# Expert rows gathered in four groups of two ring slots, and ScalarE forms the weights

## The edit

The rings keep eight slots each, but a group is two slots, and there are four groups in place of two. A pass has 64 groups and the 30 mix steps stand behind the dots of the even ones, so a step still comes once in four slots. GpSimd issues two u and two v in turn. VectorE's product with the gates goes; in its place ScalarE does one scaled copy of one column for each slot, and waits for its own result ahead of the diagonal.

```diff
-RING_G = 4
-RING = 2 * RING_G
+RING_G = 2
+RING = 8
+GROUPS = RING // RING_G
...
             plan.append(("weigh", n, i))
 
-            late = not (left and left[0][0].startswith("norm"))
+            turn = left[:1] if i % 2 == 0 else []
+            late = not (turn and turn[0][0].startswith("norm"))
             if not late:
                 plan.append(("rows of v", n, i))
-            do(left[:1], n + 1)
-            left = left[1:]
+            do(turn, n + 1)
+            left = left[len(turn):]
             if late:
                 plan.append(("rows of v", n, i))
...
             def weigh(n, i):          # ScalarE
-                m, g = HALVES * n + i, i % 2
-                a.wait_ge(weights_done, m + 1)
-                if m >= 2:
-                    a.wait_ge(v_used, RING_G * (m - 1))
-                for s in range(g * RING_G, (g + 1) * RING_G):
+                m, g = HALVES * n + i, i % GROUPS
+                a.wait_ge(gelu_done, m + 1)
+                a.wait_ge(gates_ready, 2 * n + i // (HALVES // 2) + 1)
+                for j in range(RING_G):
+                    s, k = g * RING_G + j, RING_G * i + j
+                    a.activation(weights[:, s:s + 1], acts[:, s:s + 1], ACT.Copy, scale=gates[:, n % NB, k:k + 1]).then_inc(weights_done, 1)
+                if m >= GROUPS:
+                    a.wait_ge(v_used, RING_G * (m - GROUPS + 1))
+                for j in range(RING_G):
+                    s = g * RING_G + j
+                    a.wait_ge(weights_done, RING_G * m + j + 1)
                     a.activation(diag[:, s, :], ident, ACT.Copy, scale=weights[:, s:s + 1]).then_inc(diag_ready, 1)
...
-            def weigh(n, i):          # VectorE
-                m, g, b = HALVES * n + i, i % 2, n % NB
-                ss = slice(g * RING_G, (g + 1) * RING_G)
-                v.wait_ge(gelu_done, m + 1)
-                if m >= 2:
-                    v.wait_ge(diag_ready, RING_G * (m - 1))
-                v.tensor_tensor(weights[:, ss], acts[:, ss], gates[:, b, i * RING_G:(i + 1) * RING_G], ALU.mult)\
-                    .then_inc(weights_done, 1)
```

More of the change, by code:

```diff
@@ L127, in plan_steps @@
     mix = [["norm 0", "rows 0"]] + project + s5 + attention + search
-    assert len(mix) <= HALVES
+    assert 2 * len(mix) <= HALVES
     plan = []
@@ L466, in take_dots @@
             def take_dots(n, i):
-                m, g = HALVES * n + i, i % 2
+                m, g = HALVES * n + i, i % GROUPS
                 a.wait_ge(dots_done, RING_G * (m + 1))
-                if m >= 2:
-                    a.wait_ge(weights_done, m - 1)
                 a.activation(acts[:, g * RING_G:(g + 1) * RING_G], dots[:, g * RING_G:(g + 1) * RING_G],
@@ L856, in take_dots @@
             def take_dots(n, i):
-                m, g, b = HALVES * n + i, i % 2, n % NB
+                m, g, b = HALVES * n + i, i % GROUPS, n % NB
                 for j in range(RING_G):
                     s = g * RING_G + j
-                    v.wait_ge(u_in[s], 16 * (m // 2 + 1))
+                    v.wait_ge(u_in[s], 16 * (m // GROUPS + 1))
                     if m or j:
                         v.wait_ge(dots_done, RING_G * m + j)
-                    if m >= 2 and j == 0:
-                        v.wait_ge(gelu_done, m - 1)
+                    if m >= GROUPS and j == 0:
+                        v.wait_ge(gelu_done, m - GROUPS + 1)
                     v.tensor_tensor_reduce(junk[:, :], ring_u[:, s, :], h[:, b, :], 1.0, 0.0, ALU.mult, ALU.add,
                                            dots[:, s:s + 1]).then_inc(dots_done, 1)
-            def weigh(n, i):
-                m, g, b = HALVES * n + i, i % 2, n % NB
-                ss = slice(g * RING_G, (g + 1) * RING_G)
-                v.wait_ge(gelu_done, m + 1)
-                if m >= 2:
-                    v.wait_ge(diag_ready, RING_G * (m - 1))
-                v.tensor_tensor(weights[:, ss], acts[:, ss], gates[:, b, i * RING_G:(i + 1) * RING_G], ALU.mult)\
-                    .then_inc(weights_done, 1)
             def gathered(n, i):
@@ L884, in _ @@
                   "out": out_rows, "score": score, "pairs": pairs, "ids": find_ids, "dots": take_dots,
-                  "weigh": weigh, "gathered": gathered})
+                  "gathered": gathered})
         @block.tensor
@@ L1108, in add_rows @@
                     s = g * RING_G + j
-                    pe.wait_ge(v_in[s], 16 * (m // 2 + 1))
+                    pe.wait_ge(v_in[s], 16 * (m // GROUPS + 1))
                     pe.wait_ge(diag_ready, RING_G * m + j + 1)
```

## The program it belongs to

```python
def peer(h, wq, keys, u_tab, v_tab):
    ...
        q = (xc @ wq).reshape(c, PEER_HEADS, 2, PEER_QDIM // 2)
        sc = jnp.einsum('thpd,hpkd->thpk', q, keys, preferred_element_type=jnp.float32)
        top_v, top_i = lax.top_k(sc, PEER_TOPK)
        ...
        ids = jnp.take_along_axis(cand_id, best_pos, axis=-1)
        gate = jax.nn.softmax(best_v, axis=-1)
        ug = u_tab[ids]
        act = jax.nn.gelu(jnp.einsum('td,thkd->thk', xc, ug, preferred_element_type=jnp.float32)) * gate
        vg = v_tab[ids]
        return jnp.einsum('thk,thkd->td', act.astype(vg.dtype), vg)
...
    for layer in range(DEPTH):
        h = rms_norm(x, norm_mix[layer])
        ...
        x = x + mixed @ w_out[layer]
        x = x + peer(rms_norm(x, norm_ffn[layer]), peer_wq[layer], peer_keys[layer],
                     peer_u[layer], peer_v[layer])
```

## Where the time went without the edit

| | before |
|---|---|
| median of 3 runs | 1836.35 us (1835.11 to 1844.07) |
| profiled execution, its own time | 1842.02 us |
| span of the profile | 1839.1 us |
| PE busy | 1493.1 us (81%) |
| DVE busy | 1157.0 us (63%) |
| ACT busy | 389.9 us (21%) |
| POOL busy | 1082.8 us (59%) |
| DMA moved | 649.87 MB, mean 353 GB/s |
| chain that ended last | PE 41%, DVE 32%, DMA 13%, issue 8%, POOL 4%, ACT 2% |

### Its profile

The page is one execution under the profiler, slowest core; times in us unless marked ns, Lnnn a source line. Parts: engine busy times, 40 slices in busy tenths (PEclk is TensorE's granted clock), DMA queues, the critical chain, the costliest instruction groups (busy, mean ns, idle before and its releaser), DMA issues.

```text
span 1839.1 us, 15963 instructions
## 1 busy us (share of the span) xinstructions
PE 1493.1 (81%) x4780; PEld 799.9 (43%) x4780; DVE 1157.0 (63%) x2646; ACT 389.9 (21%) x991; POOL 1082.8 (59%) x1028
## 2 busy tenths in 40 slices
PE   6758379889898589889998579879998778777777
PEld 3546235445474234445464234445455433232332
DVE  6644954867469943877468933876648965445453
ACT  2221012233221121233221111233221121111111
POOL 0000345767666655777666655666766667777774
PEclk9768789989998889988999889999998988999889
DMA  7415589989999999999999999999999989999997
GB/s 307 160 35 207 204 359 380 399 297 363 373 401 408 340 418 409 405 369 385 374 401 408 336 415 351 395 340 331 374 376 405 369 301 410 409 409 409 407 388 307
DMA packets 179053, 649.87 MB, mean 353 GB/s; under 512 B 17783, under 2 KB 19319, under 8 KB 174105
## 3 DMA queue, kind: packets, MB, share of 16 engines
q0 software_dynamic: 147456, 536.94, 76.0%
q1 hardware_dynamic: 31512, 111.92, 15.7%
HBM read 644.07 MB, written 4.72 MB: 353 GB/s over the span
## 4 chain that ended last, share of the span: by engine, by line
PE 41%; DVE 32%; DMA 13%; issue 8%; POOL 4%; ACT 2%; DVEq 0%; SPq 0%; POOLq 0%
PE ps L1112 21%; DVE junk L865 12%; DMA ring_u<-table_u,ids 11%; PE ps L934 8%; PE ps L1069 3%; POOL ring_v L1143 2%; PE ps L1082 2%; DMA ring_v<-table_v,ids 1%; PE ps L999 1%; POOL ring_u L1138 1%; DVE W L690 1%; DVE W L842 1%; DVE W L844 1%; DVE W L845 1%; PE ps L1009 1%
## 5 line engine op out<-in xcount | busy, mean ns | idle before, releaser
L1112 PE MATMUL ps<-ring_v,diag 128*128 128x512 f32 x2048 | 982.4, 636 | 229.2 <-ACT diag L480 227.6
L865 DVE CUSTOM_DVE_ANT_0 junk<-ring_u,h 128x1024 bf16<-128x1024 f32 x512 | 627.4, 1225 | 268.1 <-DMA ring_u<-table_u,ids 212.5
L1138 POOL DMA_INDIRECT ring_u<-table_u,ids x512 | 536.1, 1047 | 387.7 <-DVE ids L849 204.9
L1143 POOL DMA_INDIRECT ring_v<-table_v,ids x512 | 546.5, 1067 | 352.2 <-PE ps L1112 269.9
L1112 PEld LDWEIGHTS ps<-ring_v,diag 128*128 128x128 f32 x2048 | 412.0, 205 | 761.4 <-issue 751.6
L471 ACT ACTIVATE acts<-dots 128x4 f32<-128x4 f32 x128 | 26.3, 205 | 998.6 <-DVE dots L865 998.6
L480 ACT ACTIVATE diag<-cst,weights 128x128 f32<-128x128 f32 x512 | 163.5, 390 | 39.2 <-DVE weights L874 39.0
L934 PE MATMUL ps<-W,hT 128*128 128x384 f32 (+2 forms) x384 | 142.9, 531 | 4.0 <-DVE hT L576 2.6
L1082 PE MATMUL ps<-hT,W 128*128 128x128 f32 x1024 | 117.7, 276 | 2.7 <-DVE hT L576 2.6
L1082 PEld LDWEIGHTS ps<-hT,W 128*128 128x128 f32 x1024 | 116.0, 192 | 3.8 <-DVE hT L576 3.8
L934 PEld LDWEIGHTS ps<-W,hT 128*128 128x128 f32 x384 | 73.7, 193 | 72.3 <-issue 36.9
(11 more groups left out here) (247 smaller groups left out, 1050.4 us busy)
## 6 DMA issues: line engine op xcount, KB each, us to landing
W<-w_in SPq DMA_DIRECT2D x32, 1282.0 KB, 15.2
W<-peer_wq SPq DMA_DIRECT2D x16, 2048.0 KB, 21.0
W<-w_out SPq DMA_DIRECT2D x4, 4096.0 KB, 19.5
ring_u<-table_u,ids POOLq DMA_INDIRECT x512, 7.8
ring_v<-table_v,ids POOLq DMA_INDIRECT x512, 7.7
W<-keys_t SPq DMA_DIRECT2D x4, 1024.0 KB, 8.3
zkv<-gain_mix SPq DMA_DIRECT2D x4, 512.0 KB, 16.0
toep<-ring_u SPq DMA_DIRECT2D x1, 2048.0 KB, 7.4
```

What stands on the lines that cost most here:

```text
L865: v.tensor_tensor_reduce(junk[:, :], ring_u[:, s, :], h[:, b, :], 1.0, 0.0, ALU.mult, ALU.add, dots[:, s:s + 1]).then_inc(dots_done, 1)
L1112: mm = pe.matmul(ps[:, c, :], diag[:, s, :], ring_v[:, s, c * 512:(c + 1) * 512], start=False, stop=False, skip_group_check=True)
L1138: gp.indirect_dma_start(ring_u[:, k % RING, :], None, table_u, bass.IndirectOffsetOnAxis(ap=ids[:, b, k:k + 1], axis=0)).then_inc(u_in[k % ...
L1143: gp.indirect_dma_start(ring_v[:, k % RING, :], None, table_v, bass.IndirectOffsetOnAxis(ap=ids[:, b, k:k + 1], axis=0)).then_inc(v_in[k % ...
```

## Timing with the edit

| | before | after |
|---|---|---|
| median | 1837.55 us (4 runs) | 1968.27 us (1966.06 to 1970.78, 4 runs) |
| profiled execution, its span | 1842.02 us, 1839.1 us | 1966.06 us, 1964.2 us |
| PE, DVE busy | 1493.1, 1157.0 us | 1499.6, 1137.6 us |
| ACT, POOL busy | 389.9, 1082.8 us | 528.7, 1068.8 us |
| DMA moved, mean | 649.87 MB, 353 GB/s | 649.93 MB, 331 GB/s |

What follows compares the result with a forecast made beforehand. The prediction took GpSimd to pace the last pass and serial hand-overs between TensorE and VectorE the three mixed passes. It summed 1836 + 57 (steps' loss) - 25 (VectorE's saving) = 1868 us, between 1800 and 1920.

Steps and rivals of the forecast that it cites:

- The last pass would stay as it is: Last pass: GpSimd sets the pace, gathers and bytes are unaltered, so about 340 us at the end stay.
- VectorE's step and its wait for the gelu: VectorE, mixed passes: no longer waiting out the gelu saves about 0.5 us a group over some 50 groups, 25 us.
- ScalarE's 130 us more: ScalarE: 128 more gelus and 512 copies, some 130 us in idle time; way to first diagonal about 0.2 us longer.
- Fourteen steps in each mixed pass: Three mixed passes: odd rows of v wait for late dots, delaying next matmuls; 2 us for 14 steps each, 84 us.
- A third of it would be hidden behind the DMA: Mixed passes: a third of the 84 us loss was expected to hide behind the DMA, leaving 57 us.
- The other side: Mixed passes: v slots freed in twos feed gathers, 33 us, plus VectorE's 25: about 1780 us; faster by over 0.5%: 0.30.

## Review

### Why the direction was right and the size wrong

The change made the kernel slower by 7.0% [6.8, 7.3], 1837.6 to 1968.3 us; 1868 us were forecast, with 1920 us as the upper end. The direction and the mechanism held. The step that failed is the size of the loss: 84 us, cut by a third to 57 us, where the groups and the places of the steps cost 132 us.

- **The main cause.** In the changed kernel a mix step (a piece of the mixer or of the expert search of the next pass) comes behind the two dots of an even group, and the rows of v of the next, odd, group stand on TensorE ahead of the next step's matmuls. Those rows need dots that VectorE takes only behind its own part of the step. So TensorE stands still until they are there, and VectorE then waits for the next step's matmuls. With TensorE's order alone altered, so that the odd group's rows stand behind the next step's matmuls, the kernel took 1835.98 us, 0.9966 [0.9941, 0.9992] of the kernel before, so some 132 us came back. The loss is one of order: neither the work, nor the number of groups, nor the ring makes it by itself. The Trainium skill, in "PSUM — Partial Sum Buffer", section "Engine vs sequencer instructions", says that matmuls start and complete in program order. The trace agrees: a projection whose input was ready at 243.86 us started at 252.75, behind the odd group's rows.
- **The last pass would stay as it is.** Right: 328.2 us before, 329.5 after. GpSimd is busy 106.84 of 140 us in a stretch there, before 106.75, at 408 GB/s in both.
- **VectorE's step and its wait for the gelu would be worth 25 us.** The sign was right, the size too large: with the copies alone the kernel before took 0.9950 [0.9922, 0.9978] of its time, about 9 us. The forecast gave some 50 groups the full 0.5 us each. VectorE had waited 34.0 us in all for the gelus, but with the copies alone its idle time before the dots rose from 268.1 to 289.3 us: a part of what it saves it waits out for the gathers.
- **ScalarE's 130 us more would lie in idle time, and the first diagonal come 0.2 us later.** Right. ACT is busy 139 us more, and from the start of a gelu to the first matmul of its group it is 1.17 us in the last pass after (1752.04 to 1753.21) and 0.98 before (1606.12 to 1607.10).
- **Fourteen steps in each mixed pass would lose 2 us, 84 us in all.** The path was right (two dots behind the step, ScalarE, the rows, and only then the next step's matmuls), but the term was too small. With the groups alone changed, and the product left on VectorE, the kernel took 1.0718 [1.0674, 1.0762] of the time before, about 132 us. What it lacks is the norm, which it does not single out. A norm has 1 us on TensorE, but the projection or the query behind it had started 0.85 us after the turned rows; it now comes 9 to 11 us later. With TensorE's order altered at the six norms alone the kernel took 1924.1 us, so they hold some 44 us (give or take 12), 7 us each. The other odd groups, some 80, hold about 88 us, 1 us on average. That this is near the 84 us forecast is in part luck: 2 us for 42 steps were meant, and no run shows which steps carry the 88 us.
- **A third of it would be hidden behind the DMA, which leaves 57 us.** This deduction failed outright. (84 us less a third is 56.) No row stood behind it, and the 132 us measured are what was left after any hiding, more than the whole 84. The mixed passes took 126 us longer, and TensorE's wait for diagonals in them grew by 116 us (156.1 to 272.5). These two don't show that nothing was hidden: as TensorE's work hardly changed, its idle time had to grow about as much as the passes, and how much was hidden stays open. But the DMA slowed with the waits: over the mixed passes its mean rate fell from 372 to 338 GB/s and its share from 0.97 to 0.90. The gathers of v wait for slots that TensorE frees, and GpSimd's idle time for them rose from 269.9 to 376.3 us.
- **The other side, slots of v freed in twos feeding the gathers better, for about 1780 us.** Not borne out as a gain of its own. With groups of two and gathers in twos kept, and each step behind a pair of groups, the kernel took 0.9937 [0.9912, 0.9961] of the time before, and the copies alone gave 0.9950 [0.9922, 0.9978]. The medians of these two, 1829.96 and 1832.33 us, leave 2 us for the twos, not the 33 us of this rival.

With 132 us for the groups and 9 us for the copies the sum would be 1837.6 + 132 - 9 = 1961 us, 8 us below what was measured. The copies gained nothing clear within the groups of two: 1.0718 of the time before with VectorE's product and 1.0702 with the copies, and the intervals overlap.

### What to carry to other kernels

When a loop is cut finer and other work is woven into it, draw for each in-order engine what now stands between two pieces of the woven work, and ask what each piece between them waits for. Work whose input comes only after the other engine's half of the step belongs behind the next step's first half, not ahead of it; here moving it gave back 132 us without a change to any instruction. And take nothing off a wait for a busy DMA without a row that shows it, least of all when the waiting engine frees the slots of the next transfers: here the DMA's rate fell along with it, from 372 to 338 GB/s.

### What the runs showed of the hardware

- A gather of 128 rows is released by GpSimd every 1.24 us when it need not wait (0.94 us busy and 0.30 to the next), so eight take 9.9 us. Four slots, which are eight gathers, take 10.1 to 11.5 us in the last pass before and 10.2 to 11.0 us after, with a mean of 10.4 and 10.3 us from gelu to gelu: the issue leaves almost nothing idle. There the finer division of the ring won nothing (328.2 us before, 329.5 us after). The DMA's share is 1.03 in the same stretches, so the rows do not tell whether the issue or the DMA is the tighter limit.

Issues of two gathers and the next (columns: start, us, engine, line), changed kernel, last pass:

```profile
1758.23 0.94 POOL L1135 DMA_INDIRECT ring_u<-table_u,ids  x1 [0.30 <-issue]
1759.47 0.94 POOL L1135 DMA_INDIRECT ring_u<-table_u,ids  x1 [0.30 <-issue]
1760.72 1.33 POOL L1140 DMA_INDIRECT ring_v<-table_v,ids  x1 [0.30 <-issue]
1762.35 1.07 POOL L1140 DMA_INDIRECT ring_v<-table_v,ids  x1 [0.30 <-PE ps L1109]
```

- A scaled copy of one column on ScalarE has a mean of 287 ns, and two in a row span 0.48 us together (0.20 us for a gelu of two columns). The Trainium skill, in "ScalarE: Activation LUTs", section "Rules for kernel authors", budgets about 0.3 us for an ACTIVATE with a [128,1] pointer as bias, and about 0.83 ns an element on top. The copies here have such a pointer as their scale instead, and their 287 ns are near that figure.
